# One VectorE instruction for scores, distance table, slope and least value in the attention of a hybrid encoder

## The chip, the cores and the metric
The kernel runs on one core of one Trainium2 chip. The metric is the device time of one execution in microseconds (us), as the median of several runs. Lower is better. The profile is of one execution. Its engines are PE (TensorE, matmuls) and PEld (its weight loads), DVE (VectorE), ACT (ScalarE), POOL (GpSimd) and SP (SyncE, which issues the DMAs).

## What is computed
Two encoder layers on a sequence of 256 tokens, model width 1024, float32 throughout. Each layer normalises `x`, multiplies it with one input projection, and feeds three token mixers: windowed attention with a sink and ALiBi (6 heads of 64, 2 key/value heads), a bidirectional state-space mixer (6 heads of 64, called SSD here), and differential attention with ALiBi (4 heads, each with two maps of width 32). One output projection follows, and then a mixture of 32 experts with two experts per token. The part that the change touches is the softmax of the two attentions. Cut down, the reference has:

```python
# windowed, per head; slope and sink are constants of the head
scores = q @ k.T * 64 ** -0.5
scores = where(valid, scores - slope * abs(rel), -inf)
m = maximum(max(scores), sink)
p = exp(scores - m)
probs = p / (sum(p) + exp(sink - m))
# differential, per head and map
a = softmax(q @ k.T * 32 ** -0.5 - slope * dist)
attn = a[map 0] - lam * a[map 1]
```

## The kernel before
**Tiling.** The 256 tokens are two tiles of 128 partitions (`TT = 2`). Input and output projections are read in seven pieces, the experts' weights in chunks of 2 MB. All of them go through a ring of 8 slots in the on-chip buffer, with 3 late slots that take over memory of the mixer once it is done. SP issues the loads in a fixed order (L474 to L487), each after the step that frees its slot (`wait_freed`, L444). For example the second expert's `down` chunk waits for the mixer's step `y.5`, and the load of the fourth expert's `down` for the first half of the first expert's matmuls.

**The mixer stage** of a layer is an order written out by hand: the string `ORDER` (L96 to L106) lists steps such as `sc.5` or `cv`, and every engine runs its own part of each step in this order. Each engine counts its finished steps in one semaphore (`done`), and a step waits for the counts of the steps that it needs. The banks of the matmul memory are assigned ahead of time (L218 to L233), so a PE step may also wait until the former tenant of its bank has been read (`HELD`). Engines are in-order: a step that waits holds up everything behind it on its engine.

The steps that matter here, with `u` for a score map (0 to 5 windowed, 6 to 13 differential) and `h` for a map after the two differential maps are joined:
- `aq.c`, `cq.c`, `ak`, `ck.c`, `xbc.c`: PE multiplies 8 pieces of the projection (L689), and VectorE evacuates the bank with the row of inverse norms (L1202). `aq` and `cq` are the queries of the windowed and the differential attention, 3 and 2 steps a layer.
- `aS.c`, `cS.c`: PE computes the scores of two or four maps (L759, L766).
- `sc.u`: VectorE adds slope times distance table to the scores (two passes, one per token tile, L1322), reduces both to the row maximum (L1325), and turns that into the negated maximum, with the sink for a windowed head (L1328) and without it for a differential one (L1332). ScalarE then takes the exponential with its row sum (L1020) and, for a windowed head, the sink's term (L1023).
- `nm.h`: VectorE normalises (L1338 to L1343) or joins two differential maps (L1349 to L1356). `pT.h`: PE transposes (L774), ScalarE copies to the buffer (L1033). `oa.c`, `od.h`: PE multiplies with the values (L784, L791), ScalarE copies (L1038, L1040).
- `y.h`: PE and VectorE (L752, L1305), the SSD output of head h; `ybn` its norm on VectorE (L1360 to L1368); `yT` its transposition (L796).
- `cv`: values of the differential attention on PE (L706). Its bank is that of `sc.6`, so it waits until VectorE is done with `sc.6`.
- `ycn`, `cT`: norm and transposition of the differential output; `outA.j`, `outB.j`: the output projection (L812) without and with that part.

Around the change the order is (a line of `ORDER`):

```python
    pT.2 cq.1 sc.5 pT.3 y.5 sc.6 cS.0 sc.7 oa.0 nm.5 ybn pT.4 nm.6 cv oa.1 pT.5 yT.0 yT.1 oa.2 sc.8 sc.9 sc.10
```

Three buffers `pbuf` hold the maps in turn; `sc.u` waits for the transposition of map `u - 3`.

**The expert stage** of a layer (L863 on) gathers up to 32 tokens per expert, runs gate, up and down projections, and adds the result to the sum; PE waits for the chunk of weights at L596 and L597.

**GpSimd** writes the constants once at the start (L499 to L556), among them the distance tables `dist` (plain) and `distw` (windowed, with -1e30 outside of the window), both holding negated distances.

Of the kernel before, what the change touches and what calls it, by code (L numbers as in the profile page):

```python
# [6 lines left out]
ALU = mybir.AluOpType  # L7
ACT = mybir.ActivationFunctionType
AX_X = mybir.AxisListType.X
# [226 lines left out]
def build_encoder(nc, x_in, cols, rows, w_in, w_out, w_router, w_gate, w_up, w_down, final_w, out):  # L236
    with ExitStack() as ctx:
# [5 lines left out]
        def sb(name, shape, dt=F32, at=None):  # L243
            size = math.prod(shape[1:]) * (2 if dt == BF16 else 4)
            here = at[0] if at is not None else base[0]
            t = nc.alloc_sbuf_tensor_at(name, shape, dt, offset=here)
            (at if at is not None else base)[0] = here + -(-size // 64) * 64
            return t
# [18 lines left out]
        tie = sb("tie", [P, NE])  # L267
        prior = sb("prior", [1, 2])

        more = sb("more", [1, 2 * NE + 1], I32)  # L270
# [48 lines left out]
        den = sb("den", [P, 14, TT], at=m)  # L319
        nmx = sb("nmx", [P, 3, 14, TT], at=m)  # L320
        aneg = sb("aneg", [P, 2 * S_H], at=m)
# [603 lines left out]
        def _(act):  # L925
# [18 lines left out]
            for li in range(DEPTH):  # L944
# [3 lines left out]
                for s in STEPS:  # L948
# [66 lines left out]
                    elif kind == "sc":  # L1015
# [3 lines left out]
                        for t in range(TT):  # L1019
                            last = A(pb[:, t, :], pb[:, t, :], ACT.Exp, bias=nmx[:, 1, u, t:t + 1],  # L1020
                                     scale=A_SCALE if u < A_H else C_SCALE, accum_out=den[:, u, t:t + 1])
                        if u < A_H:
                            last = A(nmx[:, 2, u, :], nmx[:, 1, u, :], ACT.Exp, bias=rowp[:, R_SK + HEAD[u]:R_SK + HEAD[u] + 1])  # L1023
                    elif kind == "pT":
# [65 lines left out]
        def _(dve):  # L1090
            v = nc.vector
            dve.wait_ge(x_loaded, 16)

# [56 lines left out]
            for li in range(DEPTH):  # L1150
                if li > 0:
                    dve.wait_ge(sums_read_act, 2 * li)
                for s in STEPS:
# [44 lines left out]
                    elif kind in ("xbc", "cq", "aq", "ak", "ck"):  # L1198
                        dve.wait_ge(done["act"], nth(li, "act", ("rs",)))
                        to = {"xbc": lambda c: xpad[:, c, TAPS // 2:TAPS // 2 + SEQ], "cq": lambda c: cqT[:, c, :],  # L1200
                              "aq": lambda c: aqT[:, c, :], "ak": lambda: akT[:, :], "ck": lambda c: ckT[:, c, :]}[kind](*s[1:])
                        last = v.tensor_tensor(to, bank[:, 0:SEQ], root_row[:, :], ALU.mult)  # L1202
                    elif kind == "dt":
# [103 lines left out]
                    elif kind == "sc":  # L1307
# [3 lines left out]
                        if u >= 3:  # L1311
# [3 lines left out]
                            elif (w - A_H) % 2 == 0:  # L1315
                                dve.wait_ge(done["pe"], nth(li, "pe", ("pT", A_H + (w - A_H) // 2)))
                        pb = pbuf[u % 3]
                        table, slope = ((distw, SLOPE[HEAD[u]] / A_SCALE) if u < A_H
                                        else (dist, SLOPE[A_H + (u - A_H) // 2] / C_SCALE))
                        for t in range(TT):  # L1320
                            o = P * (1 - t)
                            v.scalar_tensor_tensor(pb[:, t, :], table[:, o:o + SEQ], slope, bank[:, t * SEQ:(t + 1) * SEQ],  # L1322
                                                   ALU.mult, ALU.add)
                        dve.drain()
                        v.reduce_max(nmx[:, 0, u, :], pb[:, :, :], AX_X)  # L1325
                        if u < A_H:
                            dve.drain()
                            last = v.tensor_scalar(nmx[:, 1, u, :], nmx[:, 0, u, :], -A_SCALE, nsink[:, HEAD[u]:HEAD[u] + 1],  # L1328
                                                   ALU.mult, ALU.min)
                        else:  # L1330
                            dve.drain()
                            last = v.tensor_scalar(nmx[:, 1, u, :], nmx[:, 0, u, :], -C_SCALE, None, ALU.mult)  # L1332
                    elif kind == "nm":
                        h = s[1]
                        if h < A_H:
                            u = h
                            dve.wait_ge(done["act"], nth(li, "act", ("sc", u)))
                            v.tensor_tensor(den[:, u, :], den[:, u, :], nmx[:, 2, u, :], ALU.add)  # L1338
                            dve.drain()
# [208 lines left out]
```

## Time and profile before

| | |
|---|---|
| time, median of 3 runs | 1211.71 us (1211.57 to 1214.07) |
| profiled execution | span 1213.5 us from the first to the last instruction; no other time is given for it |
| granted TensorE clock, mean | 0.897 of full speed |
| PE busy | 948.9 us (78%), 11004 matmuls |
| VectorE busy | 398.7 us (33%), 1231 instructions |
| ScalarE busy | 189.6 us (16%), 546 instructions |
| DMA | 436.64 MB, mean 360 GB/s over the span |

Busy shares are averages over stages with different limits: mixer of layer 0 up to some 165 us, its experts up to some 605 us, mixer of layer 1 up to some 765 us, and its experts. A line such as L1322 names the place in the kernel that issued the instruction. In a timeline, the bracket behind a row says how long the engine sat idle before it and what it waited for; "issue" there means nothing that the profile shows. In a table by stretch, the clock is the mean granted share of full speed.

### The profile page before, as it was taken

The numbers are of one execution on the slowest core, as the hardware profiler recorded it, in microseconds if no ns is written. First come the engines' busy times: TensorE is split into PE (matmuls) and PEld (weight loads), VectorE is DVE, ScalarE is ACT, GpSimd is POOL, SyncE is SP. The second block draws the span as 40 slices with busy tenths as digits, with TensorE's granted clock in tenths as the row PEclk, the third lists the DMA queues.
The fourth block names the chain that finished last, engine by engine and source line by source line (L and its number), as shares of the span: only waits on it lengthen the run. The fifth ranks groups of instructions, "written<-read, shape, count | busy, mean of one in ns | idle before, by whom it ended". The sixth has DMA issues, their size and how long they took to land.

```text
span 1213.5 us, 26544 instructions
## 1 busy us (share of the span) xinstructions
PE 948.9 (78%) x11004; PEld 600.0 (49%) x11004; DVE 398.7 (33%) x1231; ACT 189.6 (16%) x546; POOL 8.9 (1%) x27
## 2 busy tenths in 40 slices
PE   7999989766668787895799999895666666666964
PEld 6877855433334443453387777553333333333532
DVE  4778453111122222231176774431111111111213
ACT  2245221000001110110023352110000000000101
POOL 2000000000000000000000000000000000000000
PEclk9999989888789998997899999898888888787977
DMA  9835179999999999999995244899999999999994
GB/s 342 334 123 209 70 296 425 424 427 427 426 424 424 426 426 425 400 425 428 408 394 199 97 182 156 344 426 426 425 428 426 426 427 427 425 425 426 424 423 196
DMA packets 47435, 436.64 MB, mean 360 GB/s; under 512 B 8256, under 2 KB 10304, under 8 KB 21440
## 3 DMA queue, kind: packets, MB, share of 16 engines
q1 hardware_dynamic: 47296, 434.72, 86.5%
q8 instruction: 96, 1.57, 0.5%
q14 instruction: 43, 0.35, 0.1%
HBM read 433.65 MB, written 1.05 MB: 358 GB/s over the span
## 4 chain that ended last, share of the span: by engine, by line
PE 47%; DMA 37%; DVE 6%; issue 5%; SPq 2%; DVEq 2%; ACT 1%; another core or an unknown queue 1%; ACTq 0%
DMA ring<-in_w_up 37%; PE ps L601 13%; PE ps L689 8%; PE ps L617 5%; PE ps L812 4%; PE ps L626 3%; PE ps L569 3%; PE ps L701 2%; PE ps L589 2%; PE ps L706 1%; PE ps L752 1%; SPq L442 1%; SPq L440 1%; PE ps L791 1%
## 5 line engine op out<-in xcount | busy, mean ns | idle before, releaser
L601 PE MATMUL ps<-ring,xg 128*32 128x256 f32 x4352 | 317.3, 455 | 176.9 <-DMA ring<-in_w_up 171.5
L601 PEld LDWEIGHTS ps<-ring,xg 128*32 128x32 f32 x4352 | 170.0, 130 | 307.3 <-issue 247.1
L1135 DVE SCALAR_TENSOR_TENSOR th<-th,ps 128x128 f32<-128x128 f32 x72 | 20.7, 288 | 593.8 <-ACT th L934 593.8
L617 PE MATMUL ps<-ring,actT 128*32 128x256 f32 x2304 | 139.2, 382 | 13.5 <-issue 12.8
L617 PEld LDWEIGHTS ps<-ring,actT 128*32 128x32 f32 x2304 | 69.0, 109 | 74.6 <-DVE actT L1139 22.3
L934 ACT ACTIVATE th<-ps 128x128 f32<-128x128 f32 x72 | 20.0, 278 | 515.7 <-PE ps L601 480.1
L569 PE MATMUL ps<-xh,Pb 128*32 128x256 f32 x1152 | 79.4, 394 | 24.5 <-issue 20.4
L689 PE MATMUL ps<-hT,ring 128*128 128x256 f32 x416 | 95.3, 386 | 0.8 <-ACT hT L971 0.8
L689 PEld LDWEIGHTS ps<-hT,ring 128*128 128x128 f32 x416 | 78.6, 193 | 12.7 <-issue 1.4
L626 PE MATMUL ps<-ysb,PwT 32*128 32x256 f32 x992 | 71.8, 403 | 0.0
L569 PEld LDWEIGHTS ps<-xh,Pb 128*32 128x32 f32 x1152 | 38.5, 113 | 49.3 <-issue 24.5
L812 PE MATMUL ps<-ring,hT 128*128 128x256 f32 x256 | 60.9, 397 | 1.4 <-ACT hT L1048 1.4
L938 ACT ACTIVATE ysb<-ps 128x256 f32<-128x256 f32 x64 | 24.6, 384 | 223.7 <-PE ps L617 223.7
L626 PEld LDWEIGHTS ps<-ysb,PwT 32*128 32x128 f32 x992 | 45.4, 187 | 27.8 <-issue 26.3
L812 PEld LDWEIGHTS ps<-ring,hT 128*128 128x128 f32 x256 | 50.2, 199 | 9.6 <-ACT hT L1048 1.9
L1145 DVE STREAM_TRANSPOSE xg<-ps 128x256 f32<-128x256 f32 x72 | 29.8, 415 | 38.2 <-PE ps L569 38.1
L1020 ACT ACTIVATE pbuf<-pbuf,nmx 128x256 f32<-128x256 f32 x56 | 28.0, 500 | 40.1 <-DVE nmx L1328 24.9
L1122 DVE TENSOR_TENSOR Pw<-Pb,W 128x256 f32<-128x256 f32 x72 | 30.6, 425 | 6.9 <-issue 0.4
L1147 DVE TENSOR_TENSOR xg<-xg,fnw 128x256 f32<-128x256 f32 x72 | 30.6, 425 | 5.4
L576 PE MATMUL ps<-ident,Pw 128*128 128x128 f32 x144 | 32.3, 306 | 0.0
L1139 DVE STREAM_TRANSPOSE actT<-th 128x128 f32<-128x128 f32 x72 | 29.3, 407 | 5.7 <-issue 0.3
L576 PEld LDWEIGHTS ps<-ident,Pw 128*128 128x128 f32 x144 | 14.7, 143 | 30.8 <-DVE Pw L1122 16.5
(251 smaller groups left out, 744.0 us busy)
## 6 DMA issues: line engine op xcount, KB each, us to landing
ring<-in_w_down SPq DMA_DIRECT2D x62, 2048.0 KB, 40.4
ring<-in_w_gate SPq DMA_DIRECT2D x60, 2048.0 KB, 45.6
ring<-in_w_up SPq DMA_DIRECT2D x60, 2048.0 KB, 47.3
ring<-in_w_in SPq DMA_DIRECT2D x6, 2048.0 KB, 19.8
ring<-in_w_out SPq DMA_DIRECT2D x4, 2048.0 KB, 19.5
ring<-in_w_gate SPq DMA_DIRECT2D x8, 1024.0 KB, 29.1
ring<-in_w_up SPq DMA_DIRECT2D x8, 1024.0 KB, 31.8
ring<-in_w_in SPq DMA_DIRECT2D x4, 1024.0 KB, 21.3
```

The costliest lines, as they stand in the source:

```text
L569: last = mm(b_prep[j * SLOTS:(j + 1) * SLOTS, 0:DQ], picks[:, t, :], xh[:, t, j * DQ:(j + 1) * DQ], start=(t == 0), stop=(t == TT - 1))
L576: last = tr(b_places[:, t * P:(t + 1) * P], weighted[:, t, :], ident[:, :])
L601: last = mm(b_gate[j * SLOTS:(j + 1) * SLOTS, 0:2 * GQ], tokens[:, k, :], ring[:, low:high + 1:high - low, o:o + GQ], start=(k == 0), stop ...
L617: last = mm(b_y[j * SLOTS:(j + 1) * SLOTS, 0:DQ], actT[:, c * SLOTS:(c + 1) * SLOTS], ring[:, slot, o:o + DQ], start=(c == 0), stop=(c == ...
L626: last = mm(ps[j][:, t * DQ:(t + 1) * DQ], places_[r, t, :], y[r, :], start=False, stop=False, skip_group_check=True)
L689: last = mm(bank[:, 0:SEQ], lhs, hT[:, k, :], start=(k == 0), stop=(k == KC - 1))
L812: last = mm(bank[:, t * DQ:(t + 1) * DQ], mixT[:, c, t * P:(t + 1) * P], w_half[c // OUT_ROWS][:, c % OUT_ROWS, j * DQ:(j + 1) * DQ], star ...
L1020: last = A(pb[:, t, :], pb[:, t, :], ACT.Exp, bias=nmx[:, 1, u, t:t + 1], scale=A_SCALE if u < A_H else C_SCALE, accum_out=den[:, u, t:t + 1])
L1122: return v.tensor_tensor(weighted[:, :, :].rearrange("p t (j s) -> p t j s", j=NQ), picks[:, :, :].unsqueeze(2).broadcast_to(four), W[:, : ...
L1139: v.transpose(actT[:, :].rearrange("p (c s) -> p c s", c=FC), th[:, :].rearrange("p (q c) -> p c q", c=FC)).then_inc(S["actT_ready"], 1)
L1145: v.transpose(to[:, :, :], b_prep[:, 0:DQ].rearrange("p (q k) -> p k q", k=KC))
L1147: v.tensor_tensor(to[:, :, :], to[:, :, :], fnw[:, :].unsqueeze(2).broadcast_to([P, KC, SLOTS]), ALU.mult).then_inc(S["xg_ready"], 1)
```

## The change
Three `sc` instructions become one per token tile. `tensor_tensor_reduce` computes `(scores + table) * scale` elementwise with the immediate `scale = -slope`, writes it, and writes the minimum of these values and of a starting value: minus the sink (from memory) for a windowed head, and +1e30 (immediate) for a differential one. So the map is stored negated, and its least value is the negated maximum that the exponential needs as bias. Since the sum is multiplied by the slope, the scores must be divided by it first: the queries are evacuated with `scale / slope` of their head, held per partition in the new constant `qscale`, in a `scalar_tensor_tensor` that takes the place of the `tensor_tensor`. The exponential's scale is -1.0 for all heads. Ten small memsets write `qscale` before VectorE's first wait. The array `nmx` gives way to `low` and `sunk`.

```diff
--- before.py
+++ after.py
@@ -266,6 +266,7 @@
         iota = sb("iota", [P, SEQ + SLOTS])
         tie = sb("tie", [P, NE])
         prior = sb("prior", [1, 2])
+        qscale = sb("qscale", [P, REP + 2])
 
         more = sb("more", [1, 2 * NE + 1], I32)
 
@@ -317,7 +318,8 @@
         sp = sb("sp", [P, 4, TT * 2 * S_H], at=m)
         cum = sb("cum", [P, TT, 3, 2 * S_H], at=m)
         den = sb("den", [P, 14, TT], at=m)
-        nmx = sb("nmx", [P, 3, 14, TT], at=m)
+        low = sb("low", [P, 14, TT], at=m)
+        sunk = sb("sunk", [P, A_H, TT], at=m)
         aneg = sb("aneg", [P, 2 * S_H], at=m)
         taps = sb("taps", [P, CC * (TAPS + 1)], at=m)
         nsink = sb("nsink", [P, A_H], at=m)
@@ -1017,10 +1019,9 @@
                         act.wait_ge(done["dve"], nth(li, "dve", ("sc", u)))
                         pb = pbuf[u % 3]
                         for t in range(TT):
-                            last = A(pb[:, t, :], pb[:, t, :], ACT.Exp, bias=nmx[:, 1, u, t:t + 1],
-                                     scale=A_SCALE if u < A_H else C_SCALE, accum_out=den[:, u, t:t + 1])
+                            last = A(pb[:, t, :], pb[:, t, :], ACT.Exp, bias=low[:, u, t:t + 1], scale=-1.0, accum_out=den[:, u, t:t + 1])
                         if u < A_H:
-                            last = A(nmx[:, 2, u, :], nmx[:, 1, u, :], ACT.Exp, bias=rowp[:, R_SK + HEAD[u]:R_SK + HEAD[u] + 1])
+                            last = A(sunk[:, u, :], low[:, u, :], ACT.Exp, bias=rowp[:, R_SK + HEAD[u]:R_SK + HEAD[u] + 1])
                     elif kind == "pT":
                         h = s[1]
                         if h >= 2:
@@ -1089,6 +1090,12 @@
         @block.vector
         def _(dve):
             v = nc.vector
+            for half in range(2):
+                r = slice(half * A_D, (half + 1) * A_D)
+                for c in range(REP):
+                    v.memset(qscale[r, c:c + 1], A_SCALE / SLOPE[HEAD[A_KV * c + half]])
+                for c in range(2):
+                    v.memset(qscale[r, REP + c:REP + c + 1], C_SCALE / SLOPE[A_H + 2 * c + half])
             dve.wait_ge(x_loaded, 16)
 
             def rsqrt(s, n, scale):
@@ -1199,7 +1206,11 @@
                         dve.wait_ge(done["act"], nth(li, "act", ("rs",)))
                         to = {"xbc": lambda c: xpad[:, c, TAPS // 2:TAPS // 2 + SEQ], "cq": lambda c: cqT[:, c, :],
                               "aq": lambda c: aqT[:, c, :], "ak": lambda: akT[:, :], "ck": lambda c: ckT[:, c, :]}[kind](*s[1:])
-                        last = v.tensor_tensor(to, bank[:, 0:SEQ], root_row[:, :], ALU.mult)
+                        if kind in ("aq", "cq"):
+                            q0 = s[1] + (REP if kind == "cq" else 0)
+                            last = v.scalar_tensor_tensor(to, bank[:, 0:SEQ], qscale[:, q0:q0 + 1], root_row[:, :], ALU.mult, ALU.mult)
+                        else:
+                            last = v.tensor_tensor(to, bank[:, 0:SEQ], root_row[:, :], ALU.mult)
                     elif kind == "dt":
 
                         n = 2 * S_H
@@ -1315,27 +1326,20 @@
                             elif (w - A_H) % 2 == 0:
                                 dve.wait_ge(done["pe"], nth(li, "pe", ("pT", A_H + (w - A_H) // 2)))
                         pb = pbuf[u % 3]
-                        table, slope = ((distw, SLOPE[HEAD[u]] / A_SCALE) if u < A_H
-                                        else (dist, SLOPE[A_H + (u - A_H) // 2] / C_SCALE))
+                        if u < A_H:
+                            table, slope, least = distw, SLOPE[HEAD[u]], nsink[:, HEAD[u]:HEAD[u] + 1]
+                        else:
+                            table, slope, least = dist, SLOPE[A_H + (u - A_H) // 2], -NEG
                         for t in range(TT):
                             o = P * (1 - t)
-                            v.scalar_tensor_tensor(pb[:, t, :], table[:, o:o + SEQ], slope, bank[:, t * SEQ:(t + 1) * SEQ],
-                                                   ALU.mult, ALU.add)
-                        dve.drain()
-                        v.reduce_max(nmx[:, 0, u, :], pb[:, :, :], AX_X)
-                        if u < A_H:
-                            dve.drain()
-                            last = v.tensor_scalar(nmx[:, 1, u, :], nmx[:, 0, u, :], -A_SCALE, nsink[:, HEAD[u]:HEAD[u] + 1],
-                                                   ALU.mult, ALU.min)
-                        else:
-                            dve.drain()
-                            last = v.tensor_scalar(nmx[:, 1, u, :], nmx[:, 0, u, :], -C_SCALE, None, ALU.mult)
+                            last = v.tensor_tensor_reduce(pb[:, t, :], bank[:, t * SEQ:(t + 1) * SEQ], table[:, o:o + SEQ], -slope, least,
+                                                          ALU.add, ALU.min, low[:, u, t:t + 1])
                     elif kind == "nm":
                         h = s[1]
                         if h < A_H:
                             u = h
                             dve.wait_ge(done["act"], nth(li, "act", ("sc", u)))
-                            v.tensor_tensor(den[:, u, :], den[:, u, :], nmx[:, 2, u, :], ALU.add)
+                            v.tensor_tensor(den[:, u, :], den[:, u, :], sunk[:, u, :], ALU.add)
                             dve.drain()
                             v.reciprocal(den[:, u, :], den[:, u, :])
                             dve.drain()
```

## Rows read from the trace of the kernel before

**Rows 1.** The page: busy time of each engine; the chain that ended last, by engine and by line.
```profile
...
PE 948.9 (78%) x11004; PEld 600.0 (49%) x11004; DVE 398.7 (33%) x1231; ACT 189.6 (16%) x546; POOL 8.9 (1%) x27
...
PE 47%; DMA 37%; DVE 6%; issue 5%; SPq 2%; DVEq 2%; ACT 1%; another core or an unknown queue 1%; ACTq 0%
DMA ring<-in_w_up 37%; PE ps L601 13%; PE ps L689 8%; PE ps L617 5%; PE ps L812 4%; PE ps L626 3%; PE ps L569 3%; PE ps L701 2%; PE ps L589 2%; PE ps L706 1%; PE ps L752 1%; SPq L442 1%; SPq L440 1%; PE ps L791 1%
```

**Rows 2.** Timeline of the DMA queue (SP), 140 to 180 us: start, duration, queue, line.
```profile
...
175.42 0.33 SPq L442 DMA_DIRECT2D ring<-in_w_down  x1
```

**Rows 3.** Table by stretch: length, busy us (count) of each engine, granted clock, DMA share, GB/s.
```profile
...
12.00:97.00 85.00, 85.00 (x433) 66.94 (x432) 57.23 (x175) 23.95 (x69) 0.00 (x0) 0.98 0.66 246
97.00:116.00 19.00, 16.53 (x121) 12.40 (x119) 15.45 (x48) 10.43 (x29) 0.00 (x0) 1.00 0.86 332
116.00:137.00 21.00, 21.00 (x121) 18.68 (x118) 13.12 (x38) 9.30 (x31) 0.00 (x0) 1.00 0.01 2
145.50:149.00 3.50, 3.50 (x10) 2.79 (x9) 0.69 (x1) 0.39 (x2) 0.00 (x0) 0.52 0.95 398
```

**Rows 4.** The page's costliest groups: count, busy us, mean ns, idle before and releasers.
```profile
...
L1020 ACT ACTIVATE pbuf<-pbuf,nmx 128x256 f32<-128x256 f32 x56 | 28.0, 500 | 40.1 <-DVE nmx L1328 24.9
```

**Rows 5.** Timeline of PE, 97 to 117 us: start, duration, what, [idle before, releaser].
```profile
...
98.54 1.15 PE L766 MATMUL ps<-ckT,cqT 32*128 32x256 f32 x16
...
101.76 7.17 PE L706 MATMUL ps<-ring,hT 128*128 128x256 f32 x32 [0.47 <-DVE nmx L1332]
...
111.38 0.84 PE L796 MATMUL ps<-ident,yb 128*128 128x128 f32 x6 [0.84 <-DVE yb L1368]
113.39 1.09 PE L784 MATMUL ps<-ptb,vz 128*64 128x256 f32 x8 [1.16 <-ACT ptb L1033]
```

**Rows 6.** Timeline of PE in layer 1, 675 to 745 us.
```profile
...
699.01 7.17 PE L706 MATMUL ps<-ring,hT 128*128 128x256 f32 x32 [0.46 <-DVE nmx L1332]
```

**Rows 7.** Timeline of VectorE, 96 to 104 us.
```profile
...
97.52 0.75 DVE L1322 SCALAR_TENSOR_TENSOR pbuf<-distw,ps 128x256 f32<-128x256 f32 x2 [0.17 <-PE ps L774]
...
99.11 0.23 DVE L1328 TENSOR_SCALAR nmx<-nmx,nsink 128x2 f32<-128x2 f32 x1
...
99.95 0.75 DVE L1322 SCALAR_TENSOR_TENSOR pbuf<-dist,ps 128x256 f32<-128x256 f32 x2 [0.16 <-PE ps L766]
...
101.54 0.17 DVE L1332 TENSOR_SCALAR nmx<-nmx 128x2 f32<-128x2 f32 x1
...
103.72 0.16 DVE L1338 TENSOR_TENSOR den<-den,nmx 128x2 f32<-128x2 f32 x1
```

**Rows 8.** Timeline of VectorE, 152 to 156.5 us.
```profile
...
154.43 0.42 DVE L1169 SCALAR_TENSOR_TENSOR squares<-xh 128x256 f32<-128x256 f32 x1
...
155.13 0.08 DVE L1169 DVE_READ_ACCUMULATOR squares<-xh 128x1 f32 x1
```

**Rows 9.** Groups of VectorE by line and shape: count, busy us, mean ns, idle before.
```profile
...
L1328 DVE TENSOR_SCALAR nmx<-nmx,nsink 128x2 f32<-128x2 f32 x12 | 2.7, 229 | 0.9
L1332 DVE TENSOR_SCALAR nmx<-nmx 128x2 f32<-128x2 f32 x16 | 2.7, 169 | 1.2
```

**Rows 10.** Timeline of ScalarE, 99 to 116 us.
```profile
...
100.82 0.60 ACT L1033 ACTIVATE ptb<-ps 128x512 f32<-128x512 f32 x1 [5.21 <-PE ps L784]
...
102.50 0.28 ACT L1023 ACTIVATE nmx<-nmx,rowp 128x2 f32<-128x2 f32 x1
...
109.03 0.77 ACT L1038 ACTIVATE hT<-ps 64x256 f32<-64x256 f32 x2 [3.17 <-PE ps L706]
...
112.69 0.60 ACT L1033 ACTIVATE ptb<-ps 128x512 f32<-128x512 f32 x1
```

**Rows 11.** Timeline of VectorE, 119 to 122 us.
```profile
...
120.46 0.88 DVE L1356 SCALAR_TENSOR_TENSOR pbuf<-pbuf,den,pbuf 128x256 f32<-128x256 f32 x2
```

**Rows 12.** Timeline of PE, 119 to 154 us.
```profile
...
121.48 0.63 PE L774 MATMUL ps<-ident,pbuf 128*128 128x128 f32 x4
...
144.75 8.86 PE L812 MATMUL ps<-ring,hT 128*128 128x256 f32 x32 [0.69 <-ACT hT L1048]
```

## The prediction

> **What bounds the kernel now.** I read the page first [rows 1]. TensorE is busy 78% of the span, VectorE 33%, and the chain that ended last is 47% PE and 37% DMA of expert weights, with 6% for VectorE. The span is two mixer stages, one per layer, each followed by an expert stage that lives on the weight stream. That stream restarts only when PE frees the first slots after the mixer, as with the load issued at 175.42 us [rows 2]. So a mixer that ends d earlier starts the stream d earlier and ends the kernel d earlier, once per layer. The expert stage neither hides a gain nor enlarges it.
>
> Next the table by stretch, for layer 0 [rows 3]. From 12 to 97 us PE is busy 85.00 of 85.00 us and VectorE 57.23. From 97 to 116 PE is busy 16.53 of 19.00, VectorE 15.45. From 116 to 137 PE is busy 21.00 of 21.00. The code that the change touches runs from 42 to 131 us, yet only the middle stretch has PE idle time to give back, 2.47 us.
>
> The page holds a tempting row: the exponentials (L1020) idled 40.1 us in front, 24.9 of it for L1328 [rows 4]. But ScalarE is not the bound; that idle time is worth something only where PE stood still behind it. PE's own waits in the stretch are three [rows 5]: 0.47 us before `cv` (L706), released by the step that this change shortens; 0.84 us before `yT` (L796), by the SSD norm; 1.16 us before the last `oa` (L784), by a ScalarE copy. Layer 1 has the first again with 0.46 us [rows 6], and I take the other two as repeated.
>
> **The step itself.** A score step of the windowed heads is now two STT passes, a reduction and a small op: 97.52 to 99.34 = 1.82 us. One of the differential heads runs from 99.95 to 101.71 = 1.76 us [rows 7]. The new step is two instructions. No row shows the fused instruction. Its lower bound is the pair of STT alone, 0.75 us [rows 7]. Two STT in a row that also read out an accumulator run from 154.43 to 155.21 = 0.78 us [rows 8], 0.03 more. A scalar read from memory costs 229 - 169 = 60 ns [rows 9]; the pair L1356, which has one, takes 0.88 us [rows 11], in keeping. So I take 0.78 us for a differential step (all scalars immediate) and 0.88 + 0.03 = 0.91 us for a windowed one (the sink comes from memory). These are the nearest rows: same engine, same 128x256 tile, two tensor inputs, as L1322 itself. The upper bound is what the two passes do today, 1.8 us a step, and beyond it I try half as much again, 2.7 us.
>
> L1356 also has both tensors in the on-chip buffer and shows 0.13 us over the 0.75 of L1322, two scalars' worth. The Trainium skill ("Vector Engine (DVE) Microarchitecture Reference", section "7. Points that are easy to get wrong") says that an STT with two SBUF sources that aren't bf16 runs at half throughput. By it the L1356 pair would be over half a microsecond longer; the trace disagrees. Priced by that rule a differential step would be about 1.3 us and the sum below would stand within 0.05 us a layer.
>
> With 6 and 8 steps VectorE saves 6 x 0.91 + 8 x 0.98 = 13.3 us per layer. The five `aq` and `cq` evacuations of a layer gain a memory scalar: 5 x 0.06 = 0.3 us back. Net 13.0 us a layer, 26 us in all. ScalarE runs the same exponentials with another constant; PE and SP issue the same; no DMA is added or moved past another; no wait is added.
>
> **What of it lies on the path.** From 12 to 97 us nothing: PE covers it. Were that cover gone, the five windowed steps in it would be worth 5 x 0.91 = 4.6 us a layer.
>
> `cv` needs the bank of `sc.6`, so it waits for `sc.5`, `y.5` and `sc.6` on VectorE, in that order [rows 5, 7]. New: `cq.1` ends 0.06 later, `sc.5` runs from 97.6 to 98.5, `y.5` ends near 99.1, `sc.6` waits for PE's scores (98.54 + 1.15 = 99.69), starts near 99.85 and ends near 100.6. PE is free at 101.76 - 0.47 = 101.29. So the 0.47 us go entirely, and would with any step up to 1.3 us.
>
> `yT`: `nm.5` waits for ScalarE's exponential of `sc.5`, which stands behind the copy of `pT.2` at 100.82, itself released by PE, and ends at 102.78 [rows 10]. VectorE could start `nm.5` at 102.85 instead of 103.72 [rows 7]. The norm ends 0.87 earlier and `yT` starts at 110.5, so this gap gives 0.40 us more than the 0.47.
>
> The last `oa` takes that back. It is released by the end of a run of ScalarE copies, from the `oa.0` copy at 109.03, which PE's end of `cv` releases, to the copy of `pT.5` that ends at 113.29 [rows 10]. That run hangs on `cv` and `oa.1` on PE, not on VectorE, so it moves by 0.47, and what `yT` saved becomes a longer wait here. What is late next is ScalarE: the stage moves by 0.47 us, not by 2.47.
>
> From 116 to 137 PE is full. The normalised maps come just in time: `nm.7` ends at 120.46 + 0.88 = 121.34 [rows 11] against `pT.7` at 121.48 [rows 12], 0.14 us of slack, which faster steps widen. The tail (`ycn`, `cT`, `outB`) hangs on PE's own order.
>
> The ten memsets stand before the wait for `x`; even at the 0.23 us of the small op [rows 9] they take 2.3 us, and VectorE has nothing to do before `x` lands near 6 us. I cost them at nothing; that load is their cover. The arrays behind `qscale` move by 64 bytes, for which no row gives a price; I take none.
>
> **Sum.** 0.47 + 0.46 = 0.93 us. Of the profiled execution only the span is given, 1213.5 us; it would become 1212.6. It stands 1.8 us above the median of the runs, 1211.71 (the slowest is 1214.07). The same sum against the median gives 1210.8 us.
>
> **Rivals.**
> (B) All three gaps go: 2 x 2.47 = 4.9 us, so 1206.8 us. For it: the stretch is nearly full of VectorE work, 15.45 of 19.00. Against: the ScalarE run up to 113.29. 5%.
>
> (C) Slower, the fused instruction is dear. It decides from 1.8 us a step on, at `cv` and at `pT.7`, which has 0.14 us of slack behind three steps in a row. At 2.7 us a step `cv` comes 1.65 us later (two steps, less the slack that `y.5` has), and `pT.7` waits 6 x 0.9 - 1.65 - 0.14, or about 3.5 us more: 5.1 us a layer, 1222 us. For it: no row has this instruction. Against: the rows with two tensor inputs all take one pass. 5%.
>
> (D) The clock. From 145.5 to 149 us the granted clock was 0.52 [rows 3], nearly all at the lower level (1.2 GHz), behind PE idle that ended at 144.75. The 32 matmuls of `outB` there took 8.86 us [rows 12] where 32 of the same shape in `cv` took 7.17 [rows 5]: 1.7 us. The idle from 110.5 to 113.4 led to no fall; packed otherwise it may. One fall more: 1210.8 + 1.7 = 1212.5 us (6%). One in each layer: 1214.2 us (3%). One fewer: 1209.1 us (6%). The Trainium skill ("TensorE: Matmul & The Clock Gate", section "Part 1: The HAM clock gate") says that the monitor runs freely and doesn't reset at a kernel's start. By it one and the same stream could meet this either way, and the 2.5 us between the three runs would be such an event.
>
> (E) The change is made but `cv` stays where it is, by another wait behind the same place or a step near today's: 1211.7 us. 8%.
> The forecast has the other 67%.
>
> **How the numbers follow.** A measurement of this kernel tells 0.2% (2.4 us) from no change, so the thresholds are 1209.3 and 1214.1. Faster: B 5, D with one fall fewer 6, and 2 of the forecast's own spread make 13%. Slower: C 5, D twice 3 and 1 of spread make 9%. The same: 78%. The range leaves out B, C and D twice; it reaches from D's 1209.1 to D's 1212.5 and on by half of what separates the runs shown: 1209.0 to 1213.6.
>
> **What would show it.** Right: two VectorE instructions of 0.42 to 0.5 us per step, no wait before `cv`, near 0.5 us before `yT` and 1.6 before the last `oa`, and each mixer 0.5 us shorter. Wrong: a fused instruction above 0.65 us, a new wait of PE on its line, the last `oa` released by VectorE, or a fall of the clock between 110 and 118 us.

## The result and the profile after

The changed kernel takes 1205.08 us (median of 5 runs, 1204.68 to 1207.47) against 1211.71 us (median of 5 runs beside them, 1209.85 to 1215.15). The ratio is 0.994, with a 95% interval of 0.9922 to 0.9958: 0.6% faster, some 7 us. The forecast was 1210.8 us with a range from 1209.0, so the kernel came out faster than the range allows.

The fused step itself is what the prediction said. The groups of VectorE by line and shape, changed kernel (count | busy us, mean ns | idle before):

```profile
L1335 DVE CUSTOM_DVE_ANT_0 pbuf<-ps,dist 128x256 f32<-128x256 f32 x32 | 12.3, 422 | 18.6 <-PE ps L776 15.9 <-PE ps L768 2.1 <-issue 0.4
L1335 DVE CUSTOM_DVE_ANT_0 pbuf<-ps,distw,nsink 128x256 f32<-128x256 f32 x24 | 10.7, 482 | 4.4 <-PE ps L761 2.6 <-issue 1.2
L1335 DVE DVE_READ_ACCUMULATOR2_ANT low<- 128x1 f32 x56 | 4.7, 83 | 0.0
L1211 DVE SCALAR_TENSOR_TENSOR aqT<-ps,qscale,root_row 128x256 f32<-128x256 f32 x6 | 2.9, 484 | 6.4 <-PE ps L691 6.1 <-ACT yc L1009 0.3
```

The fused instruction costs one pass, 422 ns, plus 60 ns where its start value comes from memory. A second record, 83 ns for reading out the minimum, overlaps all but a little of it, as the timeline of VectorE shows:

```profile
99.10 0.48 DVE L1335 CUSTOM_DVE_ANT_0 pbuf<-ps,distw,nsink 128x256 f32<-128x256 f32 x1 [0.20 <-issue]
...
99.91 0.09 DVE L1335 DVE_READ_ACCUMULATOR2_ANT low<- 128x1 f32 x1
...
101.24 0.42 DVE L1335 CUSTOM_DVE_ANT_0 pbuf<-ps,dist 128x256 f32<-128x256 f32 x1 [0.76 <-PE ps L768]
...
101.94 0.08 DVE L1335 DVE_READ_ACCUMULATOR2_ANT low<- 128x1 f32 x1
```

A windowed step takes 99.10 to 100.00 = 0.90 us, a differential one 101.24 to 102.02 = 0.78 us, where they took 1.82 and 1.76 [rows 7]. VectorE's busy time as a whole fell from 398.7 to 377.2 us. The 21.5 us are less than the 26 of the forecast because the forecast counted whole steps, with the gaps between their instructions: by whole steps it is 6 x 0.92 + 8 x 0.98 less the 0.3 given back, 13.1 us a layer. The exponentials' idle time went from 40.1 [rows 4] to 28.7 us (the page of the changed kernel):

```profile
PE 945.4 (79%) x11004; PEld 598.7 (50%) x11004; DVE 377.2 (31%) x1241; ACT 189.6 (16%) x546; POOL 8.9 (1%) x27
...
L1022 ACT ACTIVATE pbuf<-pbuf,low 128x256 f32<-128x256 f32 x56 | 28.0, 500 | 28.7 <-DVE low L1335 27.6
```

Next the timeline of PE over the stretch of [rows 5]; lines are two further down than before:

```profile
102.12 0.66 PE L776 MATMUL ps<-ident,pbuf 128*128 128x128 f32 x4
102.62 7.07 PE L708 MATMUL ps<-ring,hT 128*128 128x256 f32 x32
...
110.64 0.66 PE L776 MATMUL ps<-ident,pbuf 128*128 128x128 f32 x4
111.98 0.85 PE L798 MATMUL ps<-ident,yb 128*128 128x128 f32 x6 [0.69 <-DVE yb L1372]
114.14 1.98 PE L786 MATMUL ps<-ptb,vz 128*64 128x256 f32 x8 [1.30 <-ACT ptb L1034]
116.05 1.12 PE L776 MATMUL ps<-ident,pbuf 128*128 128x128 f32 x4
```

The 0.47 us before `cv` are gone, and the other two waits stand, 0.69 and 1.30 us, with the releasers of before. Layer 1 shows the same, 0.69 and 1.31. The last two rows also show something that the prediction had named as a sign of being wrong, a fall of the clock between 110 and 118 us: behind the 1.30 us of idle time the granted clock is 0.50 from 115 to 117 us, the lower level, and the last `oa` takes 1.98 us where it took 1.09. The second profiled execution of this kernel (E6) has the same fall, 1.98 us again; E2, with the same instructions, has none there.

In this pair of executions the mixer of layer 0 ends 0.9 us earlier: the load that restarts the stream, issued at 175.42 us before [rows 2], is now issued at 174.48:

```profile
174.48 0.33 SPq L444 DMA_DIRECT2D ring<-in_w_down  x1
```

That this is close to the forecast is chance. PE reached `pT.3` 1.49 us later than before (102.12 against 100.63), mostly because 32 matmuls of the input projection ran partly at the lower clock (granted 0.91 from 30 to 50 us, against 1.00). First before, then changed:

```profile
34.69 7.15 PE L689 MATMUL ps<-hT,ring 128*128 128x256 f32 x32
```

```profile
34.50 8.84 PE L691 MATMUL ps<-hT,ring 128*128 128x256 f32 x32
```

From there to `cT` it took 43.28 us (102.12 to 145.40) against 42.80, with the fall at 115 us in it. What brought it back lies behind: `outB` took 7.17 us, where it had taken 8.86 [rows 12] at the lower clock, and from 165 to 180 us the granted clock was 0.77 instead of 0.66. What the step itself gives is therefore read from stretches without a fall, further down. It isn't 7 us in any of them. The rest shows in a view that the prediction did not read, the table by stretch of the expert stages. Columns as in [rows 3], last the GB/s. First the kernel before, then the changed one:

```profile
850.00:950.00 100.00, 66.77 (x906) 36.93 (x898) 16.74 (x49) 7.00 (x21) 0.00 (x0) 0.84 1.01 426
...
1050.00:1150.00 100.00, 70.52 (x988) 38.42 (x984) 18.49 (x54) 7.77 (x23) 0.00 (x0) 0.85 1.01 426
```

```profile
850.00:950.00 100.00, 67.30 (x866) 36.73 (x862) 15.73 (x46) 6.72 (x20) 0.00 (x0) 0.80 1.01 429
...
1050.00:1150.00 100.00, 71.61 (x1040) 39.26 (x1032) 19.13 (x56) 8.04 (x24) 0.00 (x0) 0.86 1.01 429
```

The DMA engines are full in both (share 1.01) and move the same bytes, but at 429 GB/s where they moved 426, 0.7% more. The two expert stages together last 866 us, so 0.7% is 6 us. In layer 0 it is 430 against 426 from 200 to 300 us and 428 against 425 from 300 to 400, but 425 in both from 400 to 500, so the rate differs in most of the stream and not in all of it. The bounds of the stages on PE (only the starts of these rows are used; the groups go on behind them), from the first `down` matmuls of a stage to the first transpositions of the next layer or the end of the span, first in the kernel before:

```profile
179.13 1.07 PE L617 MATMUL ps<-ring,actT 128*32 128x256 f32 x16 [0.20 <-DVE actT L1139]
...
607.65 1.58 PE L661 MATMUL ps<-ident,x 128*128 128x128 f32 x11 [0.74 <-DVE x L1495]
...
775.79 1.50 PE L617 MATMUL ps<-ring,actT 128*32 128x256 f32 x24 [0.21 <-DVE actT L1139]
```

and in the changed kernel:

```profile
178.26 1.07 PE L619 MATMUL ps<-ring,actT 128*32 128x256 f32 x16 [0.20 <-DVE actT L1146]
...
603.17 1.58 PE L663 MATMUL ps<-ident,x 128*128 128x128 f32 x11 [0.74 <-DVE x L1499]
...
768.64 1.07 PE L619 MATMUL ps<-ring,actT 128*32 128x256 f32 x16 [0.20 <-DVE actT L1146]
```

The ledger of the two profiled executions, by differences of these starts and the spans (1213.5 and 1202.9 us):

| | before | after | difference |
|---|---|---|---|
| up to the first experts | 179.13 | 178.26 | -0.87 |
| expert stage, layer 0 | 428.52 | 424.91 | -3.61 |
| mixer, layer 1 | 168.14 | 165.47 | -2.67 |
| expert stage, layer 1 | 437.71 | 434.26 | -3.45 |
| span | 1213.5 | 1202.9 | -10.6 |

7.1 us of the 10.6 lie in stages whose code was not touched. Layer 1's mixer, 2.67, is more than the step explains (0.5, below). Most of the rest is the clock. In the kernel before, the granted clock was 0.60 from 742 to 746 us, 0.50 from 757 to 759 and 0.50 from 767 to 773; in the changed one the only such stretch behind `cT` was at 759 to 766 us (0.51). The 32 matmuls of `outB` alone make 1.69 us of it, before and changed:

```profile
741.85 8.86 PE L812 MATMUL ps<-ring,hT 128*128 128x256 f32 x32 [0.69 <-ACT hT L1048]
```

```profile
737.14 7.17 PE L814 MATMUL ps<-ring,hT 128*128 128x256 f32 x32 [0.69 <-ACT hT L1049]
```

Such differences come and go between executions of one and the same kernel (E7 and E10 below are one kernel, and reach `pT.3` at 98.77 and 100.64 us), and single runs of a kernel spread by several us (the kernel before: 1209.8 to 1216.8 us in 23 runs), which is why the 10.6 of one pair of spans became 7 between medians. The profiled run of the changed kernel took 1204.68 us, 1.8 more than its span; the 1213.5 of before then belong to a run of about 1215.3 us, near the upper end of its runs.

### The profile page after: what moved, and what is told of

Read it like the earlier page. It is cut to its first block, busy times and chain, and to the rows that moved or that the text cites. A ratio compares the mean times of both kernels' runs of the same rounds, so it can differ in the third digit from the quotient of the medians.

```text
span 1202.9 us, 26498 instructions
## 1 busy us (share of the span) xinstructions
PE 945.4 (79%) x11004; PEld 598.7 (50%) x11004; DVE 377.2 (31%) x1241; ACT 189.6 (16%) x546; POOL 8.9 (1%) x27
## 4 chain that ended last, share of the span: by engine, by line
PE 47%; DMA 36%; DVE 7%; issue 5%; DVEq 2%; SPq 2%; ACT 1%; ACTq 0%
DMA ring<-in_w_up 36%; PE ps L603 14%; PE ps L691 8%; PE ps L619 6%; PE ps L814 4%; PE ps L628 3%; PE ps L571 3%; PE ps L703 2%; PE ps L591 2%; PE ps L754 1%; SPq L444 1%; SPq L442 1%; PE ps L776 1%; PE ps L793 1%; PE ps L578 1%
## 5 line engine op out<-in xcount | busy, mean ns | idle before, releaser
L691 PEld LDWEIGHTS ps<-hT,ring 128*128 128x128 f32 x416 | 79.6, 195 | 13.1 <-issue 1.4
L814 PE MATMUL ps<-ring,hT 128*128 128x256 f32 x256 | 57.5, 382 | 1.4 <-ACT hT L1049 1.4
L1022 ACT ACTIVATE pbuf<-pbuf,low 128x256 f32<-128x256 f32 x56 | 28.0, 500 | 28.7 <-DVE low L1335 27.6
```

The source lines that it names most:

```text
L691: last = mm(bank[:, 0:SEQ], lhs, hT[:, k, :], start=(k == 0), stop=(k == KC - 1))
L814: last = mm(bank[:, t * DQ:(t + 1) * DQ], mixT[:, c, t * P:(t + 1) * P], w_half[c // OUT_ROWS][:, c % OUT_ROWS, j * DQ:(j + 1) * DQ], star ...
L1022: last = A(pb[:, t, :], pb[:, t, :], ACT.Exp, bias=low[:, u, t:t + 1], scale=-1.0, accum_out=den[:, u, t:t + 1])
```

## Experiments

**Theories.** (R) The ring: `qscale` takes 64 bytes in front of `ring`, whose slots are the destination of all weight DMAs. From the allocation in the kernel, the ring began at byte 37056 of each partition, 192 past a multiple of 256, and begins at 37120, a multiple of 256. The slots are 16 KB per partition, so each of them has the ring's remainder. (S) The step: faster VectorE steps reach the expert stage in some way. (L) Luck: different stretches at the lower clock in few runs. In the recorded expectations of E1 to E6, theory A is R, and theory B is S and L together.

**E1. The kernel before with 64 bytes in front of the ring, nothing else.**

```diff
         prior = sb("prior", [1, 2])
+        pad = sb("pad", [P, 16])
```

> The kernel before with 64 unused bytes per partition in front of the ring of weights, so that all weight slots and all mixer arrays lie where the change puts them; not one instruction of the change. Theory A (the change gained mainly because the weight stream got faster at its new addresses: 427 to 430 GB/s, some 7 us of the two spans' difference): about 3 to 7 us faster than before, 1205 to 1208.5 us, and 429 to 430 GB/s in the expert stages. Theory B (the change gained by the fused instruction, on the mixers' path, and by the clock): no difference from before within 0.2%, and 426 GB/s.

Measured: 1207.17 us (6 runs) against 1213.28 (23 runs), ratio 0.9942 (0.9924 to 0.996). The stream, 1050 to 1150 us:

```profile
1050.00:1150.00 100.00, 72.06 (x1040) 39.61 (x1040) 19.25 (x56) 7.84 (x24) 0.00 (x0) 0.86 1.01 429
```

```profile
103.52 7.17 PE L707 MATMUL ps<-ring,hT 128*128 128x256 f32 x32 [0.46 <-DVE nmx L1333]
```

The wait before `cv` is still there, and the whole gain of the change with it. An unused array gives what the change gave. (A ratio that stands with an interval isn't exactly the quotient of the two medians.)

**E2. The changed kernel with the ring at its old address**, by placing `qscale` in the 64-byte cell that `prior` already holds (`prior` uses 8 bytes of it, on partition 0, and `qscale` lies behind them).

```diff
-        qscale = sb("qscale", [P, REP + 2])
+        qscale = sb("qscale", [P, REP + 2], at=[base[0] - 32])
```

> The changed kernel with qscale placed in the unused part of the slot of prior, so that the ring lies where it lay before. Everything else of the change stays. Theory A: 1 to 2 us faster than before (the 0.93 us of the forecast), 426 GB/s in the expert stages. Theory B: as fast as the changed kernel, 0.5% faster than before.

Measured: 1211.18 us (11 runs), ratio 0.9983 (0.9969 to 0.9996). Rate and PE:

```profile
1050.00:1150.00 100.00, 69.33 (x978) 38.02 (x973) 18.93 (x56) 7.31 (x22) 0.00 (x0) 0.86 1.01 425
```

```profile
102.08 0.66 PE L776 MATMUL ps<-ident,pbuf 128*128 128x128 f32 x4
102.58 7.07 PE L708 MATMUL ps<-ring,hT 128*128 128x256 f32 x32
...
143.90 0.63 PE L803 MATMUL ps<-ident,yc 128*128 128x128 f32 x4 [1.17 <-DVE yc L1387]
```

The fused step alone is worth 0.17% (0.04 to 0.31%), 2 us; the rate is the old one. Theory S falls, and with E1 so does L.

**E3, E4, E5. Which remainder.** The kernel before with 128, 320 and 192 bytes of padding: the ring at 64, 0 and 128 past a multiple of 256 (320 bytes put it on a multiple of 512 too, which 64 bytes do not). The width 32 below is E3's; E4 has 80 and E5 has 48.

```diff
+        pad = sb("pad", [P, 32])
```

> The kernel before with 128 unused bytes in front of the ring. The ring then starts at 64 bytes past a multiple of 256, where before it is at 192 past one and in the changed kernel at 0. Theory A with alignment as the cause (a slot that starts on a multiple of 256 bytes streams faster): as before, within 0.2%, 426 GB/s. If any move helps, or the cause is something else of the layout: faster by 3 us or more.

> The kernel before with 320 unused bytes in front of the ring, which then starts on a multiple of 256 bytes and of 512. Theory A with alignment to 256 as the cause: as fast as the kernel with 64 bytes (3 to 7 us faster than before), 429 to 430 GB/s. If 512 matters: faster still. Theory B: no difference from before.

> The kernel before with 192 unused bytes in front of the ring, which then starts at 128 bytes past a multiple of 256: the fourth residue. If only slots on a multiple of 256 bytes stream faster (theory A): as before within 0.2%, 426 GB/s in the expert stages. If a multiple of 128 is enough: as fast as with 64 or 320 bytes, some 6 us below before, 429 GB/s.

Measured, with GB/s from 1050 to 1150 us:

| ring past a multiple of 256 | kernel | median, runs | before beside it, runs | ratio, 95% | GB/s |
|---|---|---|---|---|---|
| 192 | before | 1213.28, 23 | | 1 | 426 |
| 64 | E3 | 1212.24, 12 | 1213.28, 23 | 0.9996 (0.9984 to 1.0008) | 426 |
| 128 | E5 | 1213.89, 11 | 1213.29, 17 | 0.9996 (0.9982 to 1.0009) | 426 |
| 0 | E1 | 1207.17, 6 | 1213.28, 23 | 0.9942 (0.9924 to 0.996) | 429 |
| 0, and 0 past 512 | E4 | 1206.70, 6 | 1213.28, 23 | 0.9943 (0.9922 to 0.9963) | 429 |

The rows of E3, E4 and E5, in this order:

```profile
1050.00:1150.00 100.00, 70.45 (x1016) 38.75 (x1016) 18.16 (x53) 8.03 (x24) 0.00 (x0) 0.86 1.01 426
```

```profile
1050.00:1150.00 100.00, 72.13 (x1010) 39.19 (x1014) 18.16 (x53) 7.32 (x22) 0.00 (x0) 0.83 1.01 429
```

```profile
1050.00:1150.00 100.00, 70.58 (x1022) 39.41 (x1015) 19.13 (x56) 8.06 (x24) 0.00 (x0) 0.88 1.01 426
```

It is all or nothing: of the four remainders only 0 is faster, the other three are alike, and a multiple of 512 adds nothing. No graded effect of distance shows.

The profiled executions say the same without any medians. In the five kernels with another remainder than 0 (before, E2, E3, E5, E9) the expert stage of layer 0 lasts 428.0 to 428.5 us and that of layer 1 437.5 to 438.2; in the eight with remainder 0 it is 424.0 to 425.6 and 433.7 to 434.7. These stages hold the gain, and no two executions overlap across the two groups.

What is paid is about the same time for every DMA packet. The mean duration of a packet in ns, by its size, over all DMAs in the traces:

| bytes | packets | 192, before | 64, E3 | 128, E5 | 0, E1 |
|---|---|---|---|---|---|
| 2048 | 8192 | 88.8 | 88.3 | 88.7 | 84.4 |
| 4096 | 2688 | 167.9 | 168.8 | 167.3 | 162.8 |
| 8192 | 2610 | 318.7 | 319.8 | 318.4 | 315.0 |
| 16384 | 23392 | 625.6 | 625.8 | 625.0 | 622.1 |

Off the multiple of 256 a packet takes 3 to 6 ns more, mostly near 4, whether it is 2 or 16 KB long and whatever the remainder. (The row of 4 KB is the least sure: over the eight kernels with remainder 0 it spreads from 162.0 to 165.6 ns, where the row of 16 KB spreads from 621.7 to 622.1.) So short packets lose more: from 12 to 30 us, where pieces of the projections arrive in packets of 2 and 4 KB, the DMA engines move 383 to 386 GB/s in the five kernels and 403 to 404 in the eight, 5% more. That costs layer 0 nothing, because PE is busy for the whole of that stretch. An estimate: 3.5 ns times 23392 packets, over 16 engines, is 5.1 us for the 16 KB packets, most of what E1 gains.

The Trainium skill has a rule that fits ("DMA: Bandwidth & Descriptors", section "How a descriptor splits into AXI transactions"): by the vendor's account, a transaction must start from a 256-byte boundary, so one that would begin past it starts at the boundary below and fetches bytes in vain. It states this where it speaks of reading, and what was moved here is the written side; it gives no time. An estimate by it: 16 KB off the boundary need 65 transactions in place of 64, and a packet of 2, 4 or 8 KB needs one more just so. The all-or-nothing pattern and the near 4 ns at every length agree with it. The same rule in its beats of 32 bytes gives another estimate: a slot's 16 KB are 512 beats, and the bytes fetched in vain would add 2 beats at remainder 64 and 6 at 192, a threefold loss, which the equal rates and packet times of the three do not show. Why the boundary costs this time, the runs leave open.

**E9. The ring alone, or the arrays around it.** The padding also moved every array behind the ring or over its late slots. This kernel leaves the ring in place and moves those by 64 bytes. (Of what the padding moved, only the ring and the small array `more`, on one partition in front of it, stay.)

```diff
         late = [base[0] - (LATE - i) * CHUNK * 4 for i in range(LATE)]
+        late = [at + 64 for at in late]
+        base[0] += 64
         arena = late[2]
```

> The kernel before, with the ring at its old addresses and every array behind or over its late slots (the mixer's and the expert stage's work arrays, so all the operands of the engines that the padded kernels had moved) 64 bytes further; all work is done. If it is where the ring itself starts that counts, that is the destination of the weight DMAs, the time stays at the kernel before's, ratio within 0.998 to 1.002, and the expert stage streams at 425 to 427 GB/s. If it is the alignment of the engines' own arrays, the ratio is about 0.994 as with 64 bytes of padding in front of the ring, and the rate may stay at 426.

Measured: 1213.08 us (12 runs) against 1212.76 (17 runs), ratio 1.0005 (0.9995 to 1.0016).

```profile
1050.00:1150.00 100.00, 71.77 (x1030) 40.13 (x1034) 18.80 (x55) 7.32 (x22) 0.00 (x0) 0.86 1.01 426
```

So it is the place of the ring itself that counts. PE reads its weights from the ring too. That the gain comes by the DMA and not by PE rests on the packets' own durations, on the rate in stretches where the DMA engines have share 1.01 and PE is only 64 to 73% busy (850 to 1150 us), and on PE's rows: the 32 matmuls of `cv` take 7.17 us from the ring at remainder 192 (before, [rows 5]) and at 0 (E1).

**E6. The changed kernel again**, to have it beside the others.

> The changed kernel once more, unedited, as the level for the two runs beside it. Both theories: 0.5% below before, no wait before cv, 0.7 us before yT and 1.3 us before the last oa.

Measured: 1207.15 us (6 runs) against 1213.29 (17 runs), ratio 0.9943 (0.9926 to 0.9959), against 0.9942 of E1. By these ratios, the padding alone can't be told from the whole change.

**E8. The step doubled.** Each fused pair is issued twice, which writes the same values again.

```diff
-                        for t in range(TT):
+                        for n, t in enumerate((0, 1, 0, 1)):
                             o = P * (1 - t)
+                            if n == 2:
+                                dve.drain()
```

> The changed kernel with each fused instruction issued twice, with a drain between the two pairs, so that a step lasts 1.6 to 1.9 us, about as long as before the change. If the step's length is on the path only before cv: a wait of about 0.6 us comes back in front of cv in each layer and the kernel is 1 to 1.5 us slower than the changed one, still some 0.4% faster than before. If the step's length carries the gain of 6 us: all of it is lost.

Measured: 1207.05 us (5 runs), ratio 0.9942 (0.9928 to 0.9955). The wait before `cv` is back, with 0.59 us:

```profile
101.75 7.17 PE L708 MATMUL ps<-ring,hT 128*128 128x256 f32 x32 [0.59 <-DVE low L1337]
...
111.68 0.85 PE L798 MATMUL ps<-ident,yb 128*128 128x128 f32 x6 [1.15 <-ACT cv L1004]
113.37 1.09 PE L786 MATMUL ps<-ptb,vz 128*64 128x256 f32 x8 [0.85 <-ACT ptb L1034]
```

With steps as long as before's the kernel keeps the level of the changed one: the step's length does not carry the gain (a windowed step lasts 1.90 us here, a differential one 1.67). Its own 1 to 2 us are too small to be seen between these two sets of runs.

**E7, E10, E11. ScalarE's order.** The prediction named ScalarE's run of copies as next late. Here ScalarE copies `pT.5` ahead of `oa.1`, by an order of its own: on the changed kernel, twice, and on the kernel of E1 (padding, no fused step).

```diff
+_late, _early = ("oa", 1), ("pT", 5)
+COUNT["act"][_late], COUNT["act"][_early] = COUNT["act"][_early], COUNT["act"][_late]
...
-                for s in STEPS:
-                    if not on("act", s):
-                        continue
+                act_steps = sorted((s for s in STEPS if on("act", s)), key=lambda s: COUNT["act"][s])
+                for s in act_steps:
```

> The changed kernel with one exchange in ScalarE's own order: the copy of pT.5 ahead of the copy of oa.1; PE and VectorE keep theirs. If the last oa hangs on ScalarE's run of copies, as the prediction had it: its wait falls from 1.31 to about 0.45 us in each layer, the copy of oa.1 (0.77 us and a gap) being out of the run, the mixers are 0.85 us shorter each, and the kernel 1.7 us faster than the changed one. If VectorE holds that place: the wait stays at 1.3 us.

> The changed kernel with ScalarE's own order once more (the copy of pT.5 ahead of the copy of oa.1), as the first look had only four runs. If the order is worth what its waits say, 0.7 us a layer net or 1.4 us (last oa's wait falls from 1.30 to 0.4, a new one of 0.63 stands at the next mixer step but in place of other waiting), the median is near 1205.7 us, ratio 0.9932. If the first median of 1202.1 us was no luck, the ratio is 0.990 to 0.991 again, and the order is worth more than the waits in front of it show.

> The kernel before with 64 bytes of padding in front of the ring and ScalarE's order as in the last one, so without the fused instruction; all work is done. If the parts add up (ring 0.9942, the order about 1.4 us or 0.0012, the fused step left out about 1 to 2 us), the ratio is near 0.993 and 1 to 2 us above the one with the fused step. If the fused step gives nothing beside the ring's place, both come out alike.

Measured on the changed kernel: 1202.07 us (4 runs), ratio 0.9902 (0.9887 to 0.9917), then 1203.76 us (6 runs), ratio 0.9932 (0.9914 to 0.995). On the padded kernel before: 1206.61 us (6 runs), ratio 0.9954 (0.9938 to 0.9971), no better than the padding alone. PE in the second measurement, E10:

```profile
100.64 0.66 PE L779 MATMUL ps<-ident,pbuf 128*128 128x128 f32 x4
101.13 7.07 PE L711 MATMUL ps<-ring,hT 128*128 128x256 f32 x32
...
110.50 0.84 PE L801 MATMUL ps<-ident,yb 128*128 128x128 f32 x6 [0.69 <-DVE yb L1374]
111.74 1.09 PE L789 MATMUL ps<-ptb,vz 128*64 128x256 f32 x8 [0.40 <-ACT ptb L1036]
...
114.06 1.15 PE L771 MATMUL ps<-ckT,cqT 32*128 32x256 f32 x16 [0.64 <-ACT hT L1047]
...
142.26 0.63 PE L806 MATMUL ps<-ident,yc 128*128 128x128 f32 x4 [1.18 <-DVE yc L1389]
```

The wait before the last `oa` falls from 1.30 to 0.40, and 0.64 come back before the next scores, which now wait for a ScalarE copy: net 0.26 us a layer. From `pT.3` (100.64) to `cT` (142.26) it is 41.62 us, against 102.08 to 143.90 = 41.82 in E2. So the order is worth 0.2 us a layer by the trace, 0.4 in all, where the expectation of E10 said 1.4: the new wait takes back more than it allowed. E11 agrees that it is too small to be seen. Against the changed kernel's own two profiled executions, with 43.28 and 43.25 us from `pT.3` to `cT`, it is 1.6 less, since those have the fall of the clock at 115 us and the two of this version, E7 and E10, do not. Whether the order keeps it away, and what else made the 5 us between E7 and E6, the runs leave open.

E10 and E11 also compare, side by side and with the ring aligned in both, the kernel with and without the fused step: 1203.76 against 1206.61 us, ratios 0.9932 and 0.9954. The expectation of E11 had 1 to 2 us for that, and equal times if the step gave nothing. The times are not equal; the two intervals overlap, so it is no more than a hint at some 3 us, not out of line with E2's 2 (0.5 to 3.8). The medians of the changed kernel with this order are the lowest of the study, below both kernels; its interval in E10 overlaps that of the changed kernel.

## Why the prediction was wrong

**The step that failed** is this one: "The arrays behind `qscale` move by 64 bytes, for which no row gives a price; I take none." Its price is what E1 measures by itself: -0.58% (-0.40 to -0.76), about -7 us, where the sum had 0. The prediction put it at nothing without a bound on either side. A bound was at hand in the page: 37% of the chain is the weight stream, so whatever changes the stream's rate by 1% moves the kernel by several us. With it goes "The expert stage neither hides a gain nor enlarges it": true for a shift of its start, but it took the stage's own length as fixed, and the change touched the destination of every weight DMA.

**The fused step**: 0.78 and 0.90 us against 0.78 and 0.91. Right, and so was reading it from the accumulator pair of L1169 [rows 8] and the price of a scalar [rows 9]. The `aq` evacuation with its memory scalar took 484 ns, 60 more than the 0.42 of before, also as priced.

**The wait before `cv`**: gone in both layers. But it was worth more than the 0.47 and 0.46 us in the brackets. From `pT.3` to the next transpositions, `pT.4`, it was 9.26 us before (100.63 to 109.89) and is 8.52 (102.12 to 110.64), so 0.74 less. The 0.27 beside the bracket lie in rows that count as busy: `cv` starts 0.50 us after `pT.3`, whose matmuls are drawn 0.66 long, and lasts 7.07 instead of 7.17. These rows of PE in the kernel before, layer 0 and then layer 1, and behind them those of layer 1 in the changed kernel, bound the stretch:

```profile
100.63 0.66 PE L774 MATMUL ps<-ident,pbuf 128*128 128x128 f32 x4
...
109.89 0.66 PE L774 MATMUL ps<-ident,pbuf 128*128 128x128 f32 x4
...
143.43 0.63 PE L801 MATMUL ps<-ident,yc 128*128 128x128 f32 x4 [1.18 <-DVE yc L1383]
...
697.89 0.66 PE L774 MATMUL ps<-ident,pbuf 128*128 128x128 f32 x4
...
740.53 0.63 PE L801 MATMUL ps<-ident,yc 128*128 128x128 f32 x4 [1.18 <-DVE yc L1383]
```

```profile
693.66 0.66 PE L776 MATMUL ps<-ident,pbuf 128*128 128x128 f32 x4
...
735.82 0.63 PE L803 MATMUL ps<-ident,yc 128*128 128x128 f32 x4 [1.51 <-DVE yc L1387]
```

From `pT.3` to `cT`, layer 0 is 42.80 us before and 41.82 in E2, 0.98 less; in layer 1, 42.64 before and 42.16 after, 0.48 less (there a stall of 0.41 us on VectorE in `ycn` took 0.33 back). Sum 1.46 us against the 0.93 predicted, and 2.1 (0.5 to 3.8) by E2's ratio. Right in kind, a little small. But the 0.98 is E2's. In the changed kernel as it was measured, layer 0 had the fall of the clock at 115 us, which cost 1.4 to 1.5 us from `pT.4` to `cT` (34.76 us against 33.30 in E2) and took the gain back. The prediction named such a fall as a rival and as a sign of being wrong, and it came, in both profiled executions of the kernel. It may be why the step (0.9983) and the padding (0.9942) do not add up in the whole change (0.9940 and 0.9943); the runs do not show that.

**What is late next**: right that the `yT` saving would become a wait before the last `oa`, released by the same ScalarE copy. The sizes were 0.69 and 1.30, not 0.5 and 1.6: `cv` came 0.16 us earlier than reckoned, and ScalarE's exponential of `sc.5` did not move with it.

**Rivals.** B gave 1206.8 us, close to the 1205.1 to 1207.2 measured, but not by its mechanism: two of its three gaps stand. C is refuted by the 422 ns (and its 6 x 0.9 - 1.65 - 0.14 is 3.6, not 3.5, so its price was 0.2 us higher in all). D names something that does come and go (`outB` takes 7.17 us in layer 0 of E2 and 8.86 in layer 1), but not the difference: E3, E5 and E9, which change addresses but don't bring the ring to remainder 0, have 11 or 12 runs each and stay within 0.05% of before, their intervals within 0.18%. E is refuted by the rows of PE. None of them held a change of the stream's rate, so a range that reached only to them could not hold the time. The range was also uneven: its upper end adds half of what separates the runs shown, its lower end does not. With that it would have begun near 1207.8 us, and 1205.08 would still lie outside.

## What to carry to other kernels

Before an added or removed array is costed at nothing, look at what it moves: which DMA destination begins where, modulo 256 bytes, and how much of the chain hangs on that transfer. In a kernel bound by a weight stream, put the ring on a multiple of 256 first; here one unused 64-byte array was worth some three times the rewriting of 56 score steps. And when a kernel gains more than its changed stage explains, compare the stages that were not touched, by their rate as well as their length.

## What was unexpected of the hardware

- A stream of weights into the on-chip buffer ran at 429 to 430 GB/s with its 16 KB slots on a multiple of 256 bytes and at 425 to 427 with remainders of 64, 128 and 192, alike for all three (850 to 1150 us): 0.7% of the rate, 0.6% of this kernel's time.
- The price is per packet and not per byte: some 4 ns more for each packet off the boundary, 84.4 against 88.8 ns at 2 KB and 622.1 against 625.6 ns at 16 KB. With packets of 2 and 4 KB the rate was 403 to 404 GB/s against 383 to 386.
- Moving the arrays behind the ring and over its late slots by 64 bytes, the ring staying where it was, changed nothing that can be measured (ratio 1.0005).
- The fused VectorE instruction (add, scale, write, minimum) runs a 128x256 float32 tile with one operand in the matmul memory in 422 ns, as fast as the plain two-tensor instruction (L1202 before, 425 ns); its accumulator read adds 83 ns that overlap all but 0.03.
- A PE wait that the trace shows with 0.47 us cost 0.74: the rest stood in rows that count as busy, whose drawn ends overlap the next row's start (`pT.3` is drawn 0.66 us long, and `cv` starts 0.50 us after it).
